# Turning the last eight input tiles with DMA transposes instead of TensorE, and asking for two weight blocks after them

## What was changed

Tiles 24 to 31 are no longer turned by TensorE. SyncE waits for each normalised tile and issues a DMA transpose from `xn` straight to `uTh`; four semaphores tell when it has landed. The buffer of the ring is free again when its transpose has landed, and the first chain of the stages 6 and 7 waits for the landing of its four tiles. The eight PSUM banks, their copies on VectorE and 64 transposes on TensorE go, in the stages 5 and 6. GpSimd asks for k1 and v1 after the transposes of tiles 30 and 31 have landed, where it asked for them when tile 25 had been normalised, and makes its copy `uThl` of the halo's last tile right after that.

```diff
+BY_DMA = 24
@@ input_order
-        tiles = [("tr", 4 * T + 4 + s) for s in range(4)] if T < 7 else []
+        tiles = [("tr", 4 * T + 4 + s) for s in range(4)] if 4 * T + 4 < BY_DMA else []
@@ build
+        ut_in = [sem("ut_in%d" % i) for i in range(NXN)]
+        def turned_by_dma(e, i):
+            e.wait_ge(ut_in[i % NXN], 16 * ((i - BY_DMA) // NXN + 1))
@@ pe_program
-                    emptied(pe, [("tr", 4 * T + s) for s in range(4)])
-                elif key == ("v", 2, 0, 2):
-                    emptied(pe, [("tr", i) for i in range(16, 32)])
+                    if 4 * T < BY_DMA:
+                        emptied(pe, [("tr", 4 * T + s) for s in range(4)])
+                    else:
+                        for s in range(4):
+                            turned_by_dma(pe, 4 * T + s)
@@ dve_program, normed(i)
-                if i >= NXN:
+                if i >= BY_DMA + NXN:
+                    turned_by_dma(dve, i - NXN)
+                elif i >= NXN:
                     full(dve, ("tr", i - NXN))
@@ dve_program, stage T (the same for turned_out(first + 2) and (first + 3))
-                turned_out(first)
-                turned_out(first + 1)
+                if first < BY_DMA:
+                    turned_out(first)
+                    turned_out(first + 1)
@@ pool_program
-            pool.wait_ge(xn_done, 26)
+            turned_by_dma(pool, 30)
+            turned_by_dma(pool, 31)
             for i in range(3, 5):
                 weights(i)
+            pool.tensor_copy(out=uThl, in_=uTh[:, :, 1920:2048]).then_inc(uthl_done, 1)
             pool.wait_ge(xn_done, 32)
             set_ones(1)
             for i in range(5, 7):
                 weights(i)
-            emptied(pool, [("tr", 31)])
-            pool.tensor_copy(out=uThl, in_=uTh[:, :, 1920:2048]).then_inc(uthl_done, 1)
@@ sp_program
             for i in range(8, 32):
                 load_x(i)
+            for i in range(BY_DMA, 32):
+                sp.wait_ge(xn_done, i + 1)
+                sp.dma_start(out=uTh[:, :, (i - 16) * 128:(i - 15) * 128], in_=xn[i % NXN], transpose=True).then_inc(ut_in[i % NXN], 16)
```

More of the change, by code:

```diff
@@ L953, in dve_program @@
                     normed(i)
-                turned_out(first + 2)
+                if first < BY_DMA:
+                    turned_out(first + 2)
                 out_of(chains[1:2])
@@ L957, in dve_program @@
                     normed(i)
-                turned_out(first + 3)
+                if first < BY_DMA:
+                    turned_out(first + 3)
                 out_of(chains[2:3])
```

## The computation

```python
def reference(x, ...):
    u = _rmsnorm(h, norm_mix_g)                       # h = x, (1, 16384, 1024)
    z = jnp.einsum('bsd,dn->bsn', u, w_in)            # contraction over the 1024 channels
    q, k, v, pz, ga, gp = jnp.split(z, offs, axis=-1)
    a = _attention_branch(q, k, v)                    # three groups: (window, dilation) = (128,1), (512,4), (2048,16)
    p = _pool_branch(pz, w_pool_grp, pool_scale)      # trailing means over 2, 4, 8, 16 tokens, minus the token
    merged = (jax.nn.sigmoid(ga) * jnp.einsum('bsc,cd->bsd', a, w_att_out)
              + jax.nn.sigmoid(gp) * jnp.einsum('bsc,cd->bsd', p, w_pool_out))
    h = h + jnp.einsum('bsd,de->bse', merged, w_out)
    m = _rmsnorm(h, norm_mlp_g)
    hid = jnp.square(jax.nn.relu(jnp.einsum('bsd,df->bsf', m, w_mlp_in)))
    h = h + jnp.einsum('bsf,fd->bsd', hid, w_mlp_out)
    return _rmsnorm(h, norm_final_g)
```

## Baseline

| what | value |
| --- | --- |
| time, median of 3 runs | 989.75 us (lowest 989.36) |
| profiled execution: its own time | 988.74 us |
| profiled execution: span of the slowest core | 987.1 us |
| busy share: PE, DVE, ACT, POOL | 96%, 60%, 36%, 5% |
| PE in the chain that ended last | 91% |
| busy in 60 to 80 us: PE, DVE, ACT | 20.00, 17.88, 17.47 us |
| busy in 80 to 100 us: PE, DVE, ACT | 20.00, 8.98, 8.78 us |
| granted TensorE clock in both | 1.00 |
| loads of w_in blocks, median us from issue to landing | 9.7 |

### One profiled run, no edit

How to read it: one execution, slowest core, us unless ns; L and a number is a source line. 1 busy time by engine, 2 the same in 40 slices (tenths; PEclk the granted TensorE clock), 3 DMA queues, 4 the chain that set the end, 5 groups by cost and what they waited for, 6 DMA issues and landing times.

```text
span 987.1 us, 16334 instructions; the slowest of 8 cores (985.8 to 987.1 us)
## 1 busy us (share of the span) xinstructions
PE 950.3 (96%) x5402; PEld 504.5 (51%) x5402; DVE 595.0 (60%) x821; ACT 356.7 (36%) x628; POOL 48.8 (5%) x67
## 2 busy tenths in 40 slices
PE   2899999999999999999999999999999999999997
PEld 1457877476776544444444444444444444444443
DVE  4795155687786443344577338475665838475577
ACT  4785177545776322222233330211112030202443
POOL 2211110102001000000000000000000000000000
PEclk9999999999999999999999999999999999999999
DMA  8973321304231950101394810504022050500034
GB/s 229 320 221 65 51 58 23 66 17 35 45 59 27 205 155 1 22 12 33 81 246 79 139 33 1 86 1 78 9 41 45 2 85 1 86 1 1 22 151 170
DMA packets 37679, 74.02 MB, mean 75 GB/s; under 512 B 21984, under 2 KB 21984, under 8 KB 35552
## 3 DMA queue, kind: packets, MB, share of 16 engines
q0 software_dynamic: 10368, 32.08, 20.4%
q1 hardware_dynamic: 27232, 40.90, 13.5%
HBM read 92.47 MB, written 8.39 MB: 102 GB/s over the span
## 4 chain that ended last, share of the span: by engine, by line
PE 91%; ACT 3%; DMA 2%; issue 2%; DVE 2%; SPq 0%; ACTq 0%; DVEq 0%; POOLq 0%
PE psf L434 67%; PE psf L478 8%; PE psf L482 6%; PE psf L489 3%; PE psf L512 1%; DMA arena<-w_in 1%; PE psf L560 1%; DMA arena<-xh 1%; PE psf L626 1%; ACT arena L757 1%; PE psf L554 1%; PE psf L574 1%; PE psf L592 1%; PE psf L609 1%; PE psf L503 1%
## 5 line engine op out<-in xcount | busy, mean ns | idle before, releaser
L434 PE MATMUL psf<-arena 128*128 128x512 bf16 x3072 | 663.7, 379 | 0.0
L434 PEld LDWEIGHTS psf<-arena 128*128 128x128 bf16 x3072 | 300.4, 98 | 361.5
L878 ACT ACTIVATE arena<-psf 128x512 f32<-128x512 f32 x128 | 76.4, 597 | 309.1 <-PE psf L434 309.1
L1068 DVE SCALAR_TENSOR_TENSOR arena<-psf,arena 128x512 f32<-128x512 f32 x224 | 166.9, 750 | 30.3 <-PE psf L434 11.4
L1056 DVE SCALAR_TENSOR_TENSOR arena<-psf,arena 128x512 bf16<-128x512 f32 x128 | 88.5, 692 | 135.4 <-ACT arena L878 135.4
L478 PE MATMUL psf<-arena 128*128 128x512 bf16 (+1 forms) x480 | 113.8, 378 | 4.0 <-DMA arena<-w_in 3.3
L1026 DVE TENSOR_TENSOR arena<-psf,arena 128x512 f32<-128x512 f32 x64 | 44.3, 692 | 96.6 <-PE psf L434 96.6
L863 ACT ACTIVATE arena<-psf 128x512 f32<-128x512 f32 x64 | 38.1, 597 | 118.4 <-PE psf L434 118.4
L834 ACT ACTIVATE arena<-arena 128x512 bf16<-128x512 f32 (+1 forms) x98 | 59.8, 618 | 29.5 <-DVE arena L988 18.9
L478 PEld LDWEIGHTS psf<-arena 128*128 128x128 bf16 x480 | 45.3, 99 | 47.9 <-issue 6.6
L482 PE MATMUL psf<-arena 128*128 128x256 bf16 x552 | 65.9, 273 | 0.0
(11 more groups left out here) (69 smaller groups left out, 473.9 us busy)
## 6 DMA issues: line engine op xcount, KB each, us to landing
arena<-xh SPq DMA_DIRECT2D x48, 512.0 KB, 12.1
arena<-w_m POOLq DMA_DIRECT2D x16, 1024.0 KB, 13.2
arena<-w_in POOLq DMA_DIRECT2D x20, 512.0 KB, 9.7
y<-arena SPq DMA_DIRECT2D x16, 512.0 KB, 2.6
arena<-w_out POOLq DMA_DIRECT2D x1, 2048.0 KB, 19.2
arena<-btab SPq DMA_DIRECT2D x3, 512.0 KB, 3.5
arena<-w_po POOLq DMA_DIRECT2D x4, 384.0 KB, 5.7
arena<-gmix_b SPq DMA_DIRECT2D x1, 512.0 KB, 8.7
```

The lines of the kernel that those rows point to most:

```text
L434: inst = pe.matmul(o, lhsT=l, rhs=r, start=i == 0, stop=i == len(pairs) - 1)
L878: act.activation(out=rtmp[no % 2], in_=w512(ps), func=AF.Relu).then_inc(relu_done, 1)
L1068: dve.scalar_tensor_tensor(out=hbuf[s][:, hs], in0=w512(full(dve, key)), scalar=r2[:, s:s + 1], in1=hbuf[s][:, hs], op0=ALU.mult, op1=ALU. ...
```

## On the chip

Run time stayed within half a per cent, up by 0.23%.

The changed kernel took 991.82 us against 989.27 us for the kernel before (medians of 18 executions each, measured in turn on the same chip): ratio 1.0023, 95% interval 1.0016 to 1.003. It became slower by 2.5 us; 986.7 us had been forecast.

A forecast was written before the change was run, and what follows sets the result against it. TensorE was taken as the bound, from 60 us on and behind the input; 989.75 us less 3.56 us for the transposes plus 0.5 us of waiting made 986.7 us, range 985.2 to 990.8 us.

The forecast's parts named there:

- What leaves TensorE: On TensorE's path in the input: two turned tiles cost 0.89 us, so eight give back 3.56 us, reaching the end.
- tile 31 in time: In front of stage 7: norms end about 85.5 us, transpose lands 3.3 us after issue, at 88.9, needed at 89.3.
- room from 80 us: In the input, VectorE and ScalarE have spare time; the roots of tiles 30, 31 move from 83.72 to 82.9 us.
- The strongest way to the other side: Ahead of stages 6 and 7: transposes take 6.2 us or queue, norms wait, TensorE stands some 7 us, about 993.
- The weight blocks: k1 and v1, behind the input's transposes: issued near 89 us, landed by 99 to 101, first used at 110.2, costing nothing.

## Review

### Why the prediction was wrong

The direction was wrong: 986.7 us was forecast, 3.1 us below the 989.75 us that it set out from; 991.8 us was measured, 2.5 us above the kernel before, outside the range of 985.2 to 990.8 us.

- **What leaves TensorE was right.** 64 transposes at 0.89 us for 16 were to give back 3.56 us on the path, and this gain was to reach the end. When the stage 7 chains that need the last tiles were put behind those that don't, with everything else of the change left in, the kernel took 985.21 us, 3.9 us less than before.
- **The step that failed: tile 31 in time.** It was put at 88.9 us (its own terms, 85.5 and 3.3, make 88.8), 0.4 us ahead of the need, with 0.5 us of waiting allowed. In the trace of the changed kernel it landed at 93.5 us on the slowest core, and TensorE stood for 1.8 to 4.6 us by core. Three terms were too small on that core. The norm of tile 31 ended at 86.7 us, not 85.5: ScalarE's root came at 83.6 us, not 82.9, and the norm began 0.6 us after it. The step from the end of the norm to the issue of its transpose, which the sum had put at nothing, took 1.8 us, to 88.5 us; 1.1 us of it because the transpose ahead kept the queue for 2.36 us instead of the median of 1.25. And the transpose took 5.0 us to land, not 3.3, which was the median of rows whose slowest was 6.2. Together 1.2 + 1.8 + 1.7 us, and so 93.5 us in place of 88.9. The sum fails without a slow transpose too: on core 1 tile 31 landed in 3.15 us, but its norm ended at 86.4 us and its issue began 0.8 us later, so it landed at 90.35 us and TensorE stood for 1.8 us.
- **Why the norm did not come earlier.** The stretch was read as TensorE's, with VectorE and ScalarE having room from 80 us, and the root was put 0.8 us earlier because a chain ahead of it ends sooner. But the room was a mean over 80 to 100 us. From 70 us to the last root, at 83.6 us, ScalarE waited for no other engine; in 70 to 80 us of the changed kernel it was busy 9.24 of 10 us on core 5. Taking 3.56 us from TensorE moved its need earlier by 3.56 us; the roots of the last tiles stayed where they were. (On core 5 the root came at 83.20 us before and at 83.63 us after, and 0.47 us is what the core was late by ahead of the change.) When ScalarE made these roots 1.85 us earlier, by emptying PSUM banks later, the waits fell to 0 to 1.5 us and the kernel took 986.87 us.
- **The price that was missing: the clock.** A wait was counted as its own length. Behind the 4.6 us wait the granted clock was 0.50, the first two chains took 3.57 and 2.65 us instead of 1.73 and 1.75, and stage 7 took 7.96 us instead of 5.36. When the wait was filled with 16 matmuls of no use, the clock stayed at the full level, stage 7 took 5.37 us on a core that had needed 7.94, and the kernel took 988.71 us, 3.1 us less than the changed kernel.
- **The strongest way to the other side was named**, a late landing with TensorE standing some 7 us ahead of stages 6 and 7, at 993 us. A late landing came in front of stage 7 alone, with a wait of 1.8 to 4.6 us and the clock's share on top; no norm waited for its buffer, which was to have made the delays add up. The 993 us lay outside the stated range, which was too narrow for a sum with 0.4 us to spare.
- **The weight blocks were judged rightly.** TensorE never waited for k1 and v1 where the change puts them. With the eight transposes and the loads asked for early as before, the kernel took 995.25 and 995.48 us.

**The main cause**, then: tile 31, the last to be turned, lands after TensorE has run out of work in front of stage 7, by 1.8 to 4.6 us, and on seven of the eight cores the clock is at half for a part of stage 7. On core 5 of the profiled execution the beginning of `LAST_IN`, the chains behind stage 7, moved by -3.56 (transposes gone) + 4.61 (wait) + 2.60 (half clock) + 0.47 (that core was later by this much already in stage 4) = +4.1 us, and 4.2 us is what the trace shows. With the two chains of stage 7 that don't need the tile put first, there was no wait and the kernel took 985.21 us. With only the first four tiles turned by DMA there was no wait either, and the kernel took 986.19 us, 2.5 us less than before; about 0.9 us of that came from a later wait for a PSUM bank that this kernel happens to avoid.

What stays open: why the last transposes are slow on most cores. No weight load ran, and SyncE's queue issued nothing else until the issue of tile 31's transpose was over (91.6 us on core 5; two further loads were issued behind it, from 91.7 us, before it had landed). The transpose of tile 31 took 3.2 us on core 1 and 5.0 us on core 5, in one execution. The trace shows an instruction load at the same time, in 85 to 86 us (on core 0 in 86 to 87), whose packet took twice as long on core 5 as on core 1 (14.4% and 7.0% of the 16 engines' time). In this kernel the two go together on all cores: at 7.0 and 8.3% tile 31 landed in 3.1 to 3.2 us (cores 1 and 0), at 10.7 to 14.9% in 4.1 to 5.0 us (the other six). With the roots made earlier they don't: there the packet of this load took 5.5 to 7.8%, and six cores still needed 4.0 to 4.9 us. What slowed the transposes was not tried.

### What to carry to other kernels

When work is taken off the bounding engine, list for each thing it then waits for who makes it, and ask whether that maker comes earlier too; a producer chain on other engines that was hidden (root, norm, issue, landing) becomes the path, and a margin of a few tenths of a microsecond at its end is no margin. Price a wait of TensorE with the half clock behind it (here up to 2.6 us on top of 4.6), and with the slowest of eight cores, not the median. The cheapest mend here was not a faster transpose but an order: put the work that doesn't need the late data in front of the work that does.

### What the runs showed of the hardware

The forecast had no price for two things. Transposes of the same size on the same queue, with no weight load beside them, spread from 3.1 to 5.0 us by core and by place in the row, and the queue's issue from 1.2 to 3.2 us. (Those of the MLP's input had spread from 3.0 to 6.2 us in the trace before, and the forecast took their median.) Here is core 5 of the changed kernel, the last two transposes alone (duration of the issue in ns, min/median/max, then the landing):

```profile
L1222 SPq DMA_TRANSPOSE arena<-arena x2: 2363/2760/3158, 85.6 to 88.5; - x2
...
DMA to landing us min/median/max: 3.8/4.4/5.0
```

And the fall of the clock made the cores differ: core 1 waited 1.8 us and ran its next chain in 1.89 us at the full clock, core 5 waited 4.6 us and ran it in 3.57 us. A loss of 1.8 to 4.6 us of waiting so became a spread of 5.8 us in the spans, of which the kernel's time takes the worst.
